# A decoder layer on one core: a new order of the first block's head and of the mixer's scale, and the weight blocks' sums moved from VectorE to GpSimd

**Trace summary.** The page is one execution under the profiler, slowest core; times in us unless marked ns, Lnnn a source line. Parts: engine busy times, 40 slices in busy tenths (PEclk is TensorE's granted clock), DMA queues, the critical chain, the costliest instruction groups (busy, mean ns, idle before and its releaser), DMA issues.

```text
span 1151.3 us, 16709 instructions
## 1 busy us (share of the span) xinstructions
PE 1125.7 (98%) x6799; PEld 926.9 (81%) x6799; DVE 788.0 (68%) x1110; ACT 516.8 (45%) x757; POOL 137.7 (12%) x174
## 2 busy tenths in 40 slices
PE   9699999999999999999999999999999999999997
PEld 6587888888888887887778888888887888888885
DVE  6796699579855656767666544455796689459845
ACT  5552455245534225434435533346652555145533
POOL 1000000000001363246672000000000000000000
PEclk9899999999999999999999999999999999999999
DMA  8052126204424531233222223532152126204401
GB/s 307 1 178 79 52 95 211 82 1 147 146 73 130 136 96 45 58 78 76 63 56 77 75 66 99 156 128 75 35 181 75 61 86 218 75 1 146 146 1 74
DMA packets 111549, 111.78 MB, mean 97 GB/s; under 512 B 30897, under 2 KB 76385, under 8 KB 111473
## 3 DMA queue, kind: packets, MB, share of 16 engines
q1 hardware_dynamic: 106912, 104.97, 29.2%
q0 software_dynamic: 4400, 5.61, 1.8%
q10 hardware_dynamic: 160, 0.14, 0.0%
HBM read 105.71 MB, written 2.10 MB: 94 GB/s over the span
## 4 chain that ended last, share of the span: by engine, by line
PE 90%; DVE 5%; ACT 1%; issue 1%; ACTq 0%; DVEq 0%
PE ps L1967 11%; PE ps L1968 11%; PE ps L1969 11%; PE ps L1827 9%; PE ps L1829 8%; PE ps L1828 8%; PE ps L1983 6%; PE ps L1984 6%; PE ps L1985 6%; PE ps L2101 2%; PE ps L1894 2%; PE ps L2145 1%; PE ps L2174 1%; PE ps L2120 1%; PE ps L2190 1%
## 5 line engine op out<-in xcount | busy, mean ns | idle before, releaser
L1490 DVE TENSOR_TENSOR w_lo<-raw,w_hi 128x1024 fp32r<-128x1024 f32 (+1 forms) x124 | 142.0, 1185 | 65.9 <-ACT w_hi L1007 65.8
L1007 ACT ACTIVATE w_hi<-raw 128x1024 fp32r<-128x1024 f32 (+1 forms) x124 | 121.0, 1025 | 114.8 <-PE ps L1985 108.2
L1983 PE MATMUL ps<-w_hi,pu_hi 128*128 128x512 f32 x352 | 138.4, 393 | 0.1
L1985 PE MATMUL ps<-w_hi,pu_lo 128*128 128x512 f32 x352 | 137.2, 390 | 0.0
L1984 PE MATMUL ps<-w_lo,pu_hi 128*128 128x512 f32 x352 | 137.1, 390 | 0.0
L1967 PE MATMUL ps<-w_hi,xg_hi 128*128 128x512 f32 x320 | 126.4, 395 | 9.5 <-DVE square L1590 9.5
L1968 PE MATMUL ps<-w_lo,xg_hi 128*128 128x512 f32 x320 | 125.5, 392 | 0.0
L1969 PE MATMUL ps<-w_hi,xg_lo 128*128 128x512 f32 x320 | 125.3, 392 | 0.0
L1265 DVE TENSOR_TENSOR w_lo<-w_raw,w_hi 128x1024 fp32r<-128x1024 f32 (+4 forms) x42 | 75.3, 1793 | 55.0 <-ACT w_hi L890 55.0
L1827 PE MATMUL ps<-xg_hi,w_hi 128*128 128x512 f32 x272 | 108.6, 399 | 0.0
L1829 PE MATMUL ps<-xg_hi,w_lo 128*128 128x512 f32 x272 | 106.1, 390 | 0.0
(11 more groups left out here) (279 smaller groups left out, 2153.8 us busy)
## 6 DMA issues: line engine op xcount, KB each, us to landing
raw<-in_ffn_w_in SPq DMA_DIRECT2D x20, 1024.0 KB, 5.1
w_raw<-in_ffn_w_in SPq DMA_DIRECT2D x20, 1024.0 KB, 5.1
w_raw<-in_w_in SPq DMA_DIRECT2D x32, 512.0 KB, 4.5
raw<-in_ffn_w_out SPq DMA_DIRECT2D x14, 1024.0 KB, 5.8
w_raw<-in_ffn_w_out SPq DMA_DIRECT2D x6, 1024.0 KB, 4.9
w_raw<-in_w_in SPq DMA_DIRECT2D x24, 256.0 KB, 3.8
raw<-in_ffn_w_in SPq DMA_DIRECT2D x16, 256.0 KB, 5.5
w_raw<-in_w_out SPq DMA_DIRECT2D x8, 512.0 KB, 4.4
```

The lines of the kernel that those rows point to most:

```text
L1007: nc.scalar.activation(w_hi[:, (BASE[i] + g) % 2, part], op_raw(g)[:, part], ACT.Copy).then_inc(up_sems["op_hi"], 1)
L1490: V.tensor_tensor(w_lo[:, sl, part], op_raw(g)[:, part], w_hi[:, sl, part].bitcast(F32), ALU.subtract).then_inc(up_sems["op_lo"], 1)
L1983: mm(bank, ph, wh, start=(k == 0 and start), stop=False)
L1985: last = mm(bank, pl, wh, start=False, stop=(stop and k == nk - 1))
```

**Old kernel.**

| | before |
|---|---|
| time, median of 3 runs | 1153.92 us (1153.02 to 1154.24) |
| the profiled execution: its time, its span | 1153.13 us, 1151.3 us |
| PE (matmuls) busy | 1125.7 us, 98% |
| DVE (VectorE) busy | 788.0 us, 68% |
| ACT (ScalarE) busy | 516.8 us, 45% |
| POOL (GpSimd) busy | 137.7 us, 12% |
| chain of work that ended last | PE 90%, DVE 5%, ACT 1%, issue 1% |
| PE busy / granted clock, 30 to 40 us | 3.88 of 10 us / 0.87 |
| PE busy / granted clock, 40 to 50 us | 7.04 of 10 us / 0.61 |
| DVE busy, 100 to 150 / 150 to 200 us | 36.06 / 46.79 of 50 us |

**Computes.**

```python
def reference(x, positions, norm_ffn1, ffn1_w_in, ffn1_w_out, norm_mix, w_in, ...):
    x = x + 0.5 * swiglu(rmsnorm(x, norm_ffn1), ffn1_w_in, ffn1_w_out)
    x = x + hybrid_mixer(rmsnorm(x, norm_mix), cos, sin, w_in, ...)   # gated attention branches
    x = x + 0.5 * swiglu(rmsnorm(x, norm_ffn2), ffn2_w_in, ffn2_w_out)
    return rmsnorm(x, norm_final)

def rmsnorm(x, g):
    return x * rsqrt(mean(x * x, axis=-1) + 1e-6) * g

def swiglu(h, w_in, w_out):
    u, v = split(h @ w_in, 2, axis=-1)
    return (silu(u) * v) @ w_out
```

**Patch.** Three things. (1) In `P` of the first block: the transposes of x come in three pairs; the second-half weights of the first block split later; S3 is summed from the first four features on; S1, S2 and S4 are summed before the variance is written; the scale is computed behind the split of operand 2; the last feature's three matmuls are issued token tile by token tile, so that each bank ends by itself. The low parts of S1, S4 and S2 move behind operand 3 of the first `U` in the first block, and all into `P` in the second; the last feature goes token tile by token tile in the second block too. (2) The mixer's variance, square root and scale go ahead of the turned features 4 to 7, and `pe_row` also waits for all copied features. In `D` 0 one pair of transposes stands a token tile later. (3) `diff`, `t1`, `t2` and `t4` of all five `U` in both blocks are instructions of GpSimd, in a stream of their own with the same waits.

```diff
+        def pool_diff(pl, i, u):
+
+            for b in (B12, B22):
+                r, value = raw_at["U", u, b]
+                pl.wait_ge(raw_landed[r], value + i * RAW_COUNT[r])
+            kind, n = before_unit(u)
+            if kind == "U":
+                pl.wait_ge(*up(i, "t2_ready", n))
+                pl.wait_ge(*up(i, "op_lo", 2 * (first_op("U", n) + 2)))
+            else:
+                pl.wait_ge(*up(i, "op_lo", 2 if kind == "P" else 2 * first_op("U", u)))
+            nc.gpsimd.tensor_tensor(raw_of(u, B_DIFF), raw_of(u, B12), raw_of(u, B22), ALU.subtract).then_inc(up_sems["diff"], 1)
+
+        def pool_t1(pl, i, u):
+
+            pl.wait_ge(*up(i, "minus", u))
+            pl.wait_ge(*up(i, "diff", u))
+            nc.gpsimd.tensor_tensor(raw_of(u, B12), raw_of(u, B12), raw_of(u, B_MINUS), ALU.add).then_inc(up_sems["t1_ready"], 1)
+
+        def pool_t2(pl, i, u):
+
+            pl.wait_ge(*up(i, "t1_ready", u))
+            nc.gpsimd.tensor_tensor(raw_of(u, B_MINUS), raw_of(u, B_MINUS), raw_of(u, B_DIFF), ALU.add).then_inc(up_sems["t2_ready"], 1)
+
+        def pool_t4(pl, i, u):
+
+            pl.wait_ge(*up(i, "t2_ready", u))
+            pl.wait_ge(*up(i, "op_lo", 2 * (first_op("U", u) + 3)))
+            nc.gpsimd.tensor_tensor(raw_of(u, B21), raw_of(u, B21), raw_of(u, B_MINUS), ALU.add).then_inc(up_sems["t4_ready"], 1)
+
+        def pool_segments(pl, i):
+
+            for kind, n, _ in SEGMENTS:
+                if kind == "P":
+                    pool_diff(pl, i, 1)
+                elif kind == "U":
+                    pool_t1(pl, i, n)
+                    pool_t2(pl, i, n)
+                    pool_t4(pl, i, n)
+                    if n % 2 == 0:
+                        pool_diff(pl, i, n + 1)
+                elif after("D", n) is not None:
+                    pool_diff(pl, i, 2 * n + 2)
...
             pl.dma_start(cos_t[:, :].bitcast(I32), positions.broadcast_to([P, T])).then_inc(pos_landed, 16)
+            pool_segments(pl, 0)
             pl.wait_ge(*up(0, "op_lo", 2 * OPS))
...
+            pool_segments(pl, 1)
...
-            act_std(act, 2 * i)
-            nc.scalar.activation(warm[:, :], ones[:, 0:1], ACT.Silu)
+                act_std(act, 2 * i)
+                nc.scalar.activation(warm[:, :], ones[:, 0:1], ACT.Silu)
             act_sum(act, i, S3)
             act_op(act, i, 2)
-            for o in SUMS[1:]:
-                act_sum(act, i, o)
+            act_sum(act, i, S1)
+            if i == 0:
+                act_std(act, 0)
+                nc.scalar.activation(warm[:, :], ones[:, 0:1], ACT.Silu)
+            act_sum(act, i, S4)
+            act_sum(act, i, S2)
             act.wait_ge(rstd_ready, 2 * i + 1)
...
-                if m % 2 and m < KD - 1:
-                    act_op_half(act, 0, (m // 2 + 1) // 2, (m // 2 + 1) % 2)
-                if m >= 4:
+                if m in (1, 3, 7):
+                    act_op_half(act, 0, (m // 2 + 1) // 2 if m < 7 else 1, 1 if m != 3 else 0)
+                if m in (5, 7):
+                    act_token_squares(act, m - 5)
                     act_token_squares(act, m - 4)
...
                 if step[0] == "first_chunks":
+                    act_std(act, 1)
                     for m in range(4, KD):
                         act_turned_hi(act, m)
                     act_split(act, 1)
-                    act_std(act, 1)
...
-        def dve_rstd(dve, n):
-
-            var, std, inv, t = (norm_s[:, i, :] for i in range(4))
+        def dve_var(dve, n):
+
+            var = norm_s[:, 0, :]
             if n:
                 dve.wait_ge(*((x_squared, 8) if n == 1 else up(1, "nat_squared", 8)))
                 link(dve, V.tensor_tensor(x_sums[:, 0, :], x_sums[:, 0, :], x_sums[:, 1, :], ALU.add))
             else:
                 dve.wait_ge(*up(0, "nat_squared", TT))
             V.tensor_scalar(var, x_sums[:, 0, :], 1.0 / D, EPS, ALU.mult, ALU.add).then_inc(var_ready, 1)
+
+        def dve_rstd(dve, n):
+
+            var, std, inv, t = (norm_s[:, i, :] for i in range(4))
+            dve.wait_ge(var_ready, n + 1)
             dve.wait_ge(std_ready, n + 1)
             link(dve, V.reciprocal(inv, std))
...
-        def dve_diff(dve, i, u):
...
-            V.tensor_tensor(raw_of(u, B_DIFF), raw_of(u, B12), raw_of(u, B22), ALU.subtract).then_inc(up_sems["diff"], 1)
...
-        def dve_t1(dve, i, u):
...
             if n == 0:
+                dve.wait_ge(*up(i, "xs_ready", 4))
+            else:
                 dve.wait_ge(*up(i, "xs_ready", KD))
-            else:
                 dve.wait_ge(*up(i, "sum_ready", n))
...
-            dve_sum(dve, i, S3)
             if i:
+                dve_sum(dve, i, S3)
                 dve_op(dve, i, 1)
-                for o in (S1, S2, S4):
-                    dve_sum(dve, i, o)
-            dve_rstd(dve, 2 * i)
+            for o in (S1, S2, S4):
+                dve_sum(dve, i, o)
+            dve_var(dve, 2 * i)
+            if i:
+                dve_rstd(dve, 2 * i)
             dve_sum_lo(dve, i, S3)
             dve_op(dve, i, 2)
-            dve_diff(dve, i, 1)
             if i == 0:
-                for o in (S1, S2, S4):
-                    dve_sum(dve, i, o)
+                dve_rstd(dve, 0)
                 dve_more_gains(dve)
-            dve_sum_lo(dve, i, S1)
+            if i:
+                for o in SUMS[1:]:
+                    dve_sum_lo(dve, i, o)
...
-            if u == 1:
-                dve_sum_lo(dve, i, S4)
-                dve_sum_lo(dve, i, S2)
+            if u == 1 and i == 0:
+                for o in SUMS[1:]:
+                    dve_sum_lo(dve, i, o)
...
-            dve_t1(dve, i, u)
             dve_op(dve, i, g0 + 2)
...
             dve_op(dve, i, g0 + 3)
-            dve_t2(dve, i, u)
...
             dve_op(dve, i, g0 + 4)
-            dve_t4(dve, i, u)
...
-            if u % 2 == 0:
-                dve_diff(dve, i, u + 1)
...
-                dve_diff(dve, i, u + 1)
                 dve_op(dve, i, g0 + 4)
...
-                if m % 2 and m < KD - 1:
-                    dve_op_half(dve, 0, (m // 2 + 1) // 2, (m // 2 + 1) % 2)
+                if m in (1, 3, 7):
+                    dve_op_half(dve, 0, (m // 2 + 1) // 2 if m < 7 else 1, 1 if m != 3 else 0)
+                if m == 3:
+                    dve_sum(dve, 0, S3)
             dve_segments(dve, 0)
             for step in STEPS:
                 if step[0] == "first_chunks":
+                    dve_var(dve, 1)
+                    dve_rstd(dve, 1)
                     for m in range(4, KD):
                         dve_gained_lo(dve, 1, m, turned_bank(m))
                     for m in range(4, KD):
                         dve_feature(dve, m)
                     dve_split(dve, 1)
-                    dve_rstd(dve, 1)
...
         def pe_row(pe):
             pe.wait_ge(diag_ready, 1)
+            pe.wait_ge(x_feature, KD)
             for tt in range(TT):
...
-                if i == 0 and k in (1, 3):
-                    pe_first_transposes(pe, k + 1, {1: 4, 3: KD}[k])
+                if i == 0 and k in (1, 2, 3):
+                    pe_first_transposes(pe, 2 * k, 2 * k + 2)
                 elif i and k == 2:
                     pe_nat(pe, i, 7)
                 pe.wait_ge(g_hi, KD * norm + k + 1)
                 if k % 2 == 0:
                     pe_op_ready(pe, i, k // 4, half)
                 wh, wl = (w[:, sl, (k % 4) * T:(k % 4) * T + T] for w in (w_hi, w_lo))
+                if k == KD - 1:
+
+                    pe.wait_ge(g_lo, KD * norm + KD)
+                    for tt in range(TT):
+                        tokens = slice(tt * P, tt * P + P)
+                        mm(ps[:, tt, :], xg_hi[:, k, tokens], wh, start=False, stop=False)
+                        mm(ps[:, tt, :], xg_hi[:, k, tokens], wl, start=False, stop=False)
+                        mm(ps[:, tt, :], xg_lo[:, k, tokens], wh, start=False, stop=True).then_inc(up_sems["plain"], 1)
+                    continue
                 for tt in range(TT):
                     tokens = slice(tt * P, tt * P + P)
                     mm(ps[:, tt, :], xg_hi[:, k, tokens], wh, start=(k == 0), stop=False)
                     mm(ps[:, tt, :], xg_hi[:, k, tokens], wl, start=False, stop=False)
                 pe.wait_ge(g_lo, KD * norm + k + 1)
                 for tt in range(TT):
-                    last = mm(ps[:, tt, :], xg_lo[:, k, tt * P:tt * P + P], wh, start=False, stop=(k == KD - 1))
-                    if k == KD - 1 or (k == 3 and tt == TT - 1):
-                        last.then_inc(up_sems["plain"], 1)
+                    last = mm(ps[:, tt, :], xg_lo[:, k, tt * P:tt * P + P], wh, start=False, stop=False)
+                if k == 3:
+                    last.then_inc(up_sems["plain"], 1)
...
-                    if o == 0 and tt % 2 == 0:
+                    if o == 0 and tt in ((1, 2) if d == 0 else (0, 2)):
                         pe_turn(pe, i, u, tt // 2)
```

(5 more changed lines are left out.)

**Forecast.** TensorE, busy 98% of the span, was taken to bound the kernel, so its waits count. 1153.9 us, less 8.5 for shorter waits and low clock, plus 1.5 for GpSimd's sums, gave 1147 us, between 1141 and 1154.

**Outcome.** Slower: a run takes 5.9% more time than it did.

The changed kernel takes 1221.66 us (median of 4 runs, 1220.48 to 1222.62) against 1153.81 us for the kernel before: a ratio of 1.0588, 95% interval 1.057 to 1.0607. It is slower by 67.9 us, outside the predicted range.

A forecast was written before the change was run, and what follows sets the result against it.

The forecast's parts named there:

- TensorE's gap at the end of the plain part: TensorE's 9.1 us wait for the first product of silu and v, queued on VectorE, shrinks to about 3 us.
- the low clock behind it: Behind that wait, matmuls stand 0.43 us apart instead of 0.23 at about half clock; some 2 us, to go.
- the mixer's wait: TensorE waits 1.1 us for the mixer's scale; up to 1 us of it was to be gained.
- They cost port time: In the units, GpSimd's sums and VectorE's splits slow each other on SBUF; VectorE loses about 9 us a unit.
- Double buffering should hide most of this: Over both blocks, most of VectorE's loss in stretched splits stays hidden; 1 to 2 us allowed for the rest.
- The sums `t1`, `t2` and `t4` end near 131.8, 139 and 146 us: GpSimd's 128x2048 sums, 7 to 8 us each beside VectorE, end about when ScalarE wants them.
- The way to slower: Late sums, stretched splits pile up in odd units; TensorE waits 1.5 us in each of ten units; 1160 us, chance 0.12.

**Why the prediction was wrong.**

The prediction said 1147 us, 6.8 us faster; measured were 1221.66, 67.9 us slower. Main cause: an instruction of VectorE that reads two tensors from SBUF is held until the GpSimd sum under way has ended, by up to 4.4 us, and those instructions stand ahead of TensorE's next operands. With the sums left on VectorE and all else of the change kept, the kernel took 1143.53 us; so the sums on GpSimd cost 78.1 us. With the same sums on GpSimd, each cut in four instructions, it took 1168.21. (A sum here is an addition of weight blocks, 128x2048; a half split is the VectorE instruction that makes the low part of half a weight block, 128x1024; a unit is a group of seven products, of which there are ten.)

- **TensorE's gap at the end of the plain part shrinks from 9.1 to about 3 us, the low clock behind it goes, and so does the mixer's wait: right but for the clock.** With the new order alone, the sums left on VectorE, the kernel took 1143.53 us, 10.4 us faster, where 8 to 9 were forecast. The wait at the end of the plain part fell from 9.1 to 1.9 us, and the mixer's 1.1 us went. The low clock, put at 2 us, stayed: a granted clock of 0.50 for 3.3 us behind the wait, where it had been 4.5, and TensorE's busy time fell by 0.7 us only. The total came out because the waits gave more than forecast. In the changed kernel the wait fell to 4.1 us: the 2.28 us weight difference had left VectorE, but GpSimd's sum held up a half split there, which with its second half took 6.75 us instead of 2.35.

- **"They cost port time" (the two engines disturb each other when both read SBUF): right in kind, and the step that failed is how the row was read.** In the mixer a half split took 2.14 us instead of 1.2, and a GpSimd instruction beside it 2.27 instead of 1.27. I took this for two engines sharing, each at about half speed, with a loss of about 9 us a unit spread thinly over many instructions. The size of that loss was not far off: VectorE lost 13 us a unit (130 us in ten). What was wrong is how it falls. The same stretch of the kernel before reads otherwise with one more row, the GpSimd instruction that came first:

```profile
441.22 1.28 POOL L830 TENSOR_TENSOR tmp_b<-pool,cos_t 128x512 f32<-128x512 f32 x1 [4.23 <-DVE probs L1448]
```

  It ends at 442.50. The split, issued at 441.45, ends at 443.59, 1.09 us later, close to the 1.2 us that it takes alone; the next GpSimd instruction ends at 444.74, 1.15 us behind the split, where it takes 1.27 alone. Each waited until the other's instruction had ended. So the hold grows with the length of GpSimd's instruction, and a sum of 128x2048 (4.54 to 4.62 us when it isn't held itself) is 3.6 times as long as the 1.28 us in the mixer. The Trainium skill, page "SBUF — State Buffer", section "Who interferes with whom", states that a VectorE instruction with two SBUF inputs contends with a GpSimd instruction that reads SBUF; by the same page's section "SBUF: two separate sides", the second to start blocks fully until the first is done. The trace agrees: a product of 0.74 us took 5.10 and ended 0.56 us behind the sum, one of 0.16 us took 4.55 and ended 0.03 us behind it, and the instructions that read one operand from PSUM ran on beside a sum, two in 1.27 us.

- **"Double buffering should hide most of this; I allow 1 to 2 us": wrong, by the term's size.** The sums on GpSimd cost 78.1 us (1221.66 against 1143.53). In the profiles TensorE's waits for VectorE's low parts and products are 34.4 + 18.8 + 4.8 = 58.0 us against 3.2 with the sums on VectorE, and TensorE is busy for 1145.2 us against 1125.0 with the same matmuls, at a mean granted clock of 0.978 against 0.994: together 54.8 + 20.2 = 75.0 of the 77.1 us between the spans. The slack is short: in the kernel before, the first half split of the second unit's operand 3 ended at 134.07 us and the first matmul on that operand started at 136.51, 2.4 us later. A hold of 1.1 us fits in it; one of 4.4 us doesn't, and two in a row kept TensorE waiting for 6.0 us.

- **The sums `t1`, `t2` and `t4` end near 131.8, 139 and 146 us, about when ScalarE wants them: right, and not what cost.** In the changed kernel they ended at 131.3, 136.8 and 143.5. They took 4.54 to 5.5 us, not the estimated 7 to 8, and ScalarE never waited for GpSimd. With each sum cut in four, one took 7.6 us instead of 5.2, and yet the kernel went down to 1168.21 us. So it is the length of GpSimd's instruction that matters most, and neither the lateness of its result nor the total time of the sums: the same sums, on the same engine, and 53.5 of 78.1 us came back.

- **The way to slower was named, with 1160 us.** It had late sums and stretched splits piling up in the units, at 1.5 us each, with a chance of 0.12 for slower. The sums were not late, the splits were held, and it was 78.1 us in ten units, 7.8 us each on average, the wait at the end of the plain part included.

What stays open: whether the holds of about 1.1 us make all of the 24.7 us that are left with the sums in four. There TensorE's waits for VectorE are 16.8 us more and its busy time 5.7 us more than with the sums on VectorE, and ScalarE has no wait for GpSimd; but a run with still shorter holds and sums in time was not made, since in sixteen pieces the sums came late. Open is also why, with the sums in sixteen, two half splits were held through 14 pieces each.

**What to carry to other kernels.**

Idle time of GpSimd is not free for elementwise work on SBUF: before moving an instruction there, look at which VectorE instructions run at that time, and whether they read two tensors from SBUF (a small one with a single SBUF tensor was held too, 1.21 us instead of 0.17). Compare the length of one GpSimd instruction with the slack of those, not the sums of busy time. If the work has to be there, cut it so that a piece is shorter than the slack, but not much finer: in one instruction the kernel took 1221.7 us, in four 1168.2, in sixteen 1214.2, and with the work left on VectorE 1143.5. And where two engines look slow side by side, subtract the ends: if one ends its own length behind the other, it was held and not slowed.

**What was not expected of the hardware.**

- Cutting has a price on GpSimd. With no VectorE instruction beside it, one and the same sum of 128x2048 took 4.60 us in one instruction, 5.03 in four and 6.75 in sixteen: some 0.14 us for each further piece. In sixteen, and with the turns that VectorE gets, `t1`, `t2` and `t4` took 8.7 to 11.7 us.
- Cutting does not always bound the hold. With the sums in sixteen, a half split of 1.2 us took 6.57 us twice, held through 14 pieces of 0.4 us that ran one behind the other.
- With the sums in sixteen, ScalarE's waits for GpSimd are 109.5 us, and the kernel (1214.2 us) is almost as slow as with whole sums (1221.7), mainly by another cause: finer pieces shorten the holds and delay the sums. The total time alone would not have told the two causes apart; VectorE's busy time (828.2 us whole, 803.2 in four, 748.9 in sixteen) and the releasers of ScalarE's waits do.
